# Expert stage: ScalarE places the biases in PSUM before the products and copies the output rows; VectorE clips straight from PSUM

## The edit

ScalarE copies the bias of a chunk from SBUF into that chunk's PSUM bank once the chunk before has been taken (`next_bias`, and `next_y` for Y), and full tiles accumulate on top of it without a start flag. VectorE's add of a full tile is gone, and its two clips read PSUM. ScalarE copies the full tile's output rows out of PSUM (`take_y`). The five bias loads of the next expert are issued by ScalarE at the head of `last` rather than between its steps. TensorE waits for `bias_set` ahead of each chunk. The low part of unit 13 moves from the end of `last` to the head of `first`. Half tiles keep their adds on VectorE. Before the first expert, TensorE writes each bank once (`set_banks`).

```diff
 def split_product(pe, out, high, low, short, w_high, w_low, ks, first, last, seeded=False):
...
+            def take_y(g):
+                act.wait_ge(s["y_ps"], g + 1)
+                act.activation(y_sb[:, :], Y[:, :], ACT.Copy).then_inc(s["y_taken"], 1)
+            def set_bias(c):
+                act.activation(GU[c][:, :], b_gu[:, c * BANK:(c + 1) * BANK], ACT.Copy).then_inc(s["bias_set"], 1)
+            def set_y():
+                act.activation(Y[:, :], b_d[:, :], ACT.Copy).then_inc(s["y_set"], 1)
+            def next_bias(g, c):
+                act.wait_ge(s["gu_taken"], g * GU_CHUNKS + (c + 2))
+                set_bias(c)
+            def next_y(g):
+                act.wait_ge(s["y_taken"], g + 2)
+                set_y()
...
             # ScalarE, last(i, g, n)
+                act.wait_ge(s["bias_set"], (g + 1) * GU_CHUNKS)
+                act.wait_ge(s["y_set"], g + 1)
+                for c in range(GU_CHUNKS):
+                    bias(n, c)
+                bias_down(n)
                 act.wait_ge(s["gu_ps"], g * GU_CHUNKS + 1)
                 high(n, 0)
                 tanh_of(g, 0)
-                bias(n, 0)
+                act.wait_ge(bg_in[0], n * 16 + 16)
+                next_bias(g, 0)
...
                 high(n, 8)
                 tanh_of(g, 3)
-                bias(n, 3)
                 a_high(g, 1)
+                act.wait_ge(bg_in[3], n * 16 + 16)
+                next_bias(g, 3)
                 high(n, 9)
                 high(n, 10)
                 x_high(g + 1)
...
                 for m in (12, 13, 14, 15):
                     high(n, m)
+                take_y(g)
                 store_last(i, g)
-                bias_down(n)
+                act.wait_ge(s["bd_in"], n * 16 + 16)
+                next_y(g)
...
             # VectorE, gates(e, g, c, n)
-                if n == P:
-                    ch.link(dve.tensor_tensor(pre[:, :], GU[c][:, :], b_gu[:, cols], ALU.add))
+                gate_in, up_in = halves_of(GU[c][:, :]) if n == P else (gate[0:n], up[0:n])
...
-                dve.tensor_scalar(gate[0:n], gate[0:n], LIMIT, None, ALU.min).then_inc(s["gate_ready"], 1)
-                ch.link(dve.tensor_scalar(up[0:n], up[0:n], LIMIT, -LIMIT, ALU.min, ALU.max))
+                dve.tensor_scalar(gate[0:n], gate_in, LIMIT, None, ALU.min).then_inc(s["gate_ready"], 1)
+                ch.link(dve.tensor_scalar(up[0:n], up_in, LIMIT, -LIMIT, ALU.min, ALU.max))
...
             # VectorE, end of last(e, g, n); first begins with low(i, FIRST_LOWS), FIRST_LOWS = 13
-                low(n, 12)
-                low(n, 13)
-                take_y(e, g)
+                for m in range(12, FIRST_LOWS):
+                    low(n, m)
+                end_links()
...
             # TensorE, tile(i, g)
-                        pe.wait_ge(s["gu_taken"], g * GU_CHUNKS + 1)
+                    pe.wait_ge(s["bias_set"], g * GU_CHUNKS + (c + 1))
...
-                pe.wait_ge(s["y_taken"], g + 1)
+                pe.wait_ge(s["y_set"], g + 1)
```

More of the change, by code:

```diff
@@ L1146, with split_product @@
 BF16 = mybir.dt.bfloat16
-def split_product(pe, out, high, low, short, w_high, w_low, ks, first, last):
+def split_product(pe, out, high, low, short, w_high, w_low, ks, first, last, seeded=False):
     for k in ks:
-        pe.matmul(out, high(k), w_high(k), start=(k == first), stop=False)
-        pe.matmul(out, low(k), w_high(k), start=False, stop=False)
+        pe.matmul(out, high(k), w_high(k), start=(k == first), stop=False, skip_group_check=seeded)
+        pe.matmul(out, low(k), w_high(k), start=False, stop=False, skip_group_check=seeded)
     for k in ks:
-        mm = pe.matmul(out, short(k), w_low(k), start=False, stop=(k == last))
+        mm = pe.matmul(out, short(k), w_low(k), start=False, stop=(k == last), skip_group_check=seeded)
     return mm
@@ L1194, in expert_phase @@
         by_groups = lambda x: x.rearrange("p k (q i) -> p k q i", i=SQUARE)
+        halves_of = lambda ap: [ap.rearrange("p (j two) -> p j two", two=2)[:, :, n] for n in range(2)]
         act_of = lambda c: acted[:, c * (BANK // 2):(c + 1) * (BANK // 2)]
@@ L1201, in expert_phase @@
         names = """ident_ready rows_free ids_free ids_seen x_turned x_hi_ready x_ready bg_in0 bg_in1 bg_in2
-            bg_in3 bd_in hi_done lo_done gu_ps gu_taken gate_ready tanh_ready acted_ready aT_ps a_hi_ready a_ready y_ps y_taken
+            bg_in3 bd_in hi_done lo_done gu_ps gu_taken gate_ready tanh_ready acted_ready aT_ps a_hi_ready a_ready y_ps y_taken bias_set y_set banks_set
             slots_made dve_chain pool_chain table_chain low_free""".split()
@@ L1391, in first @@
                 tanh_of(g, 1)
+                next_bias(g, 1)
                 high(i, 20)
@@ L1396, in first @@
                 a_high(g, 0)
+                next_bias(g, 2)
                 high(i, 23)
@@ L1407, in plain @@
                     tanh_of(g, c, n)
+                    if c < 2:
+                        next_bias(g, c)
                 a_high(g, 0, n)
+                next_bias(g, 2)
                 tanh_of(g, 3, n)
                 a_high(g, 1, n)
+                next_bias(g, 3)
                 a_high(g, 2, n)
@@ L1461, in last @@
                 tanh_of(g, 1)
-                bias(n, 1)
+                act.wait_ge(bg_in[1], n * 16 + 16)
+                next_bias(g, 1)
                 high(n, 4)
@@ L1467, in last @@
                 tanh_of(g, 2)
-                bias(n, 2)
                 high(n, 7)
                 a_high(g, 0)
+                act.wait_ge(bg_in[2], n * 16 + 16)
+                next_bias(g, 2)
                 act.wait_ge(s["gu_ps"], g * GU_CHUNKS + 4)
@@ L1488, in _ @@
                 act.wait_ge(s[f"pp_stored{n}"], 16 * len(range(n, TILES, PP_SLOTS)))
+            bias(0, 0)
             for m in range(4):
                 high(0, m)
-            bias(0, 0)
+            act.wait_ge(s["banks_set"], 1)
+            act.wait_ge(bg_in[0], 16)
+            set_bias(0)
             x_high(0)
@@ L1497, in _ @@
             bias_down(0)
-            for m in range(8, 16):
+            for c in range(1, GU_CHUNKS):
+                act.wait_ge(bg_in[c], 16)
+                set_bias(c)
+                high(0, c + 7)
+            for m in range(11, 16):
                 high(0, m)
+            act.wait_ge(s["bd_in"], 16)
+            set_y()
             experts(act, first, mid, last)
@@ L1536, in gates @@
                     dve.wait_ge(s["acted_ready"], g * GU_CHUNKS + c)
-                dve.wait_ge(bg_in[c], e * 16 + 16)
                 dve.wait_ge(s["gu_ps"], g * GU_CHUNKS + (c + 1))
                 cols = slice(c * BANK, (c + 1) * BANK)
-                if n == P:
-                    ch.link(dve.tensor_tensor(pre[:, :], GU[c][:, :], b_gu[:, cols], ALU.add))
-                else:
+                gate_in, up_in = halves_of(GU[c][:, :]) if n == P else (gate[0:n], up[0:n])
+                if n < P:
+                    dve.wait_ge(bg_in[c], e * 16 + 16)
                     ch.link(dve.tensor_tensor(pre[0:n, :], GU[c][n:P, :], b_gu[n:P, cols], ALU.add))
                     ch.link(dve.tensor_tensor(pre[0:n, :], GU[c][0:n, :], pre[0:n, :], ALU.add))
-                dve.tensor_scalar(gate[0:n], gate[0:n], LIMIT, None, ALU.min).then_inc(s["gate_ready"], 1)
-                ch.link(dve.tensor_scalar(up[0:n], up[0:n], LIMIT, -LIMIT, ALU.min, ALU.max))
+                dve.tensor_scalar(gate[0:n], gate_in, LIMIT, None, ALU.min).then_inc(s["gate_ready"], 1)
+                ch.link(dve.tensor_scalar(up[0:n], up_in, LIMIT, -LIMIT, ALU.min, ALU.max))
                 dve.sem_inc(s["gu_taken"], 1)
@@ L1552, in swiglu, with end_links, take_y @@
                 dve.scalar_tensor_tensor(act_of(c)[0:n], up[0:n], 1.0, gate[0:n], ALU.add, ALU.mult).then_inc(s["acted_ready"], 1)
[L1554 to L1557, removed]
+            def end_links():
+                assert ch.n == 2 * GU_CHUNKS, ch.n
+                dve.sem_inc(s["dve_chain"], EXPERT_LINKS - ch.n)
+            def take_y(e, g, n):
+                assert ch.n == EXPERT_LINKS - 1, ch.n
                 dve.wait_ge(s["bd_in"], e * 16 + 16)
                 dve.wait_ge(s["y_ps"], g + 1)
[L1560 to L1564, removed]
+                ch.link(dve.tensor_tensor(y_sb[0:n, :], Y[n:P, :], b_d[n:P, :], ALU.add))
+                dve.tensor_tensor(y_sb[0:n, :], Y[0:n, :], y_sb[0:n, :], ALU.add).then_inc(s["y_taken"], 1)
             def first(i, g):
+                low(i, FIRST_LOWS)
                 low(i, 14)
@@ L1590, in first @@
                 a_low(g, 2)
-                take_y(i, g)
+                end_links()
             def plain(e, g, n):
@@ L1724, in _ @@
             x_low(0)
-            for m in range(4, 14):
+            for m in range(4, FIRST_LOWS):
                 low(0, m)
@@ L1741, in product @@
                     return split_product(pe, out, lambda k: hl[:, k, 0, :], lambda k: hl[:, k, 1, :], lambda k: bf[:, k, :],
```

(11 more changed lines are left out.)

## The computation

```python
gu = lax.ragged_dot(xs, w_gu, group_sizes) + b_gu[sorted_e]
gate = jnp.minimum(gu[:, ::2], SWIGLU_LIMIT)
up = jnp.clip(gu[:, 1::2], -SWIGLU_LIMIT, SWIGLU_LIMIT)
act = (up + 1.0) * (gate * jax.nn.sigmoid(SWIGLU_ALPHA * gate))
y = lax.ragged_dot(act.astype(w_down.dtype), w_down, group_sizes) + b_down[sorted_e]
```

## The kernel as it stood

| quantity | value |
|---|---|
| median of 3 runs | 5181.77 us (5178.63 to 5181.9) |
| profiled execution | 5181.73 us, its span 5180.1 us |
| TensorE matmul, whole span | 4944.9 us, 95% |
| VectorE, whole span | 3505.3 us, 68% |
| ScalarE, whole span | 2426.8 us, 47% |
| 1300 to 3500 us (experts): TensorE / VectorE / ScalarE busy | 2131.59 / 1710.31 / 1126.91 us of 2200 |

### One profiled run, no edit

One profiled execution on the slowest core, in us unless ns is written; L12 is line 12 of the kernel. 1 busy time (PEld: TensorE's weight loads), 2 busy tenths in 40 slices (PEclk: granted clock), 3 DMA queues, 4 the chain that ended last, 5 costly groups with the idle time before them and its releaser, 6 DMA issues. The chain is left out here.

```text
span 5180.1 us, 79665 instructions
## 1 busy us (share of the span) xinstructions
PE 4944.9 (95%) x25109; PEld 3380.2 (65%) x25110; DVE 3505.3 (68%) x6916; ACT 2426.8 (47%) x3847; POOL 954.1 (18%) x1237
## 2 busy tenths in 40 slices
PE   7999999799999999999999999989999899999899
PEld 4666666466666666666666666656666677777466
DVE  5545445578787878777777787775557666666277
ACT  4222222445454545555555555533333567777254
POOL 0000000121212221111111111211010099600000
PEclk9999999899999999999999999999999999999999
DMA  8767777656564657777777777744442500000333
GB/s 278 257 232 252 240 251 236 244 174 212 161 221 160 218 172 237 239 229 234 236 235 234 245 242 240 241 168 140 141 145 89 184 6 7 7 9 7 139 117 105
DMA packets 435343, 930.40 MB, mean 180 GB/s; under 512 B 69264, under 2 KB 85584, under 8 KB 434384
## 3 DMA queue, kind: packets, MB, share of 16 engines
q1 hardware_dynamic: 364256, 766.79, 44.4%
q10 hardware_dynamic: 35328, 87.57, 5.1%
q0 software_dynamic: 35584, 73.72, 4.6%
HBM read 777.36 MB, written 152.67 MB: 180 GB/s over the span
## 5 line engine op out<-in xcount | busy, mean ns | idle before, releaser
L1353 ACT ACTIVATE w_hi<-stage 128x1024 fp32r<-128x1024 f32 (+1 forms) x800 | 797.8, 1017 | 624.1 <-PE GU L1155 353.0
L1513 DVE TENSOR_TENSOR w_lo_gate<-stage,w_hi 128x1024 bf16<-128x1024 f32 (+1 forms) x800 | 927.1, 1175 | 139.2 <-ACT w_hi L1353 80.9
L1152 PE MATMUL GU<-w_hi,x_hl 128*128 128x512 f32 x2048 | 855.9, 418 | 24.2 <-DVE x_hl L1518 19.7
L1153 PE MATMUL GU<-w_hi,x_hl 128*128 128x512 f32 x2048 | 803.1, 392 | 0.0
L1308 POOL DMA_INDIRECT h<-hn,ids x304 | 306.7, 1009 | 1438.3 <-DVE x_hl L1518 1331.7
L1152 PE MATMUL Y<-w_hi,a_hl 128*128 128x512 f32 x1024 | 459.1, 448 | 42.4 <-DVE a_hl L1528 42.4
L1155 PE MATMUL GU<-w_lo_gate,x_bf 128*128 128x512 bf16 x2048 | 498.0, 381 | 0.0
L1152 PEld LDWEIGHTS GU<-w_hi,x_hl 128*128 128x128 f32 x2048 | 386.7, 189 | 130.5 <-issue 25.2
L1153 PEld LDWEIGHTS GU<-w_hi,x_hl 128*128 128x128 f32 x2048 | 386.9, 189 | 78.9
L1153 PE MATMUL Y<-w_hi,a_hl 128*128 128x512 f32 x1024 | 403.2, 394 | 0.0
L1359 ACT ACTIVATE h<-pre 128x256 f32<-128x256 f32 (+1 forms) x304 | 132.0, 434 | 464.8 <-DVE pre L1545 279.8
(11 more groups left out here) (657 smaller groups left out, 9907.0 us busy)
## 6 DMA issues: line engine op xcount, KB each, us to landing
stage<-in_expert_w_gate_up_dram SPq DMA_DIRECT2D x512, 512.0 KB, 5.0
stage<-in_expert_w_down_dram SPq DMA_DIRECT2D x224, 512.0 KB, 7.2
stage<-w_in_lo SPq DMA_DIRECT2D x150, 512.0 KB, 5.2
stage<-in_w_out_dram SPq DMA_DIRECT2D x67, 512.0 KB, 4.4
expert_rows<-zero_y SPq DMA_DIRECT2D x64, 512.0 KB, 6.7
stage<-w_out_rows SPq DMA_DIRECT2D x64, 512.0 KB, 4.4
b_gu<-in_expert_b_gate_up_dram ACTq DMA_DIRECT2D x128, 256.0 KB, 4.8
expert_rows<-h ACTq DMA_DIRECT2D x64, 512.0 KB, 4.1
```

The costliest lines, as they stand in the source:

```text
L1152: pe.matmul(out, high(k), w_high(k), start=(k == first), stop=False)
L1153: pe.matmul(out, low(k), w_high(k), start=False, stop=False)
L1353: act.activation(w_hi[:, c, ks, :], staged, ACT.Copy).then_inc(s["hi_done"], 1)
L1513: dve.tensor_tensor(w_lo[:, c, ks, :], staged, w_hi[:, c, ks, :], ALU.subtract).then_inc(s["lo_done"], 1)
```

## Measured

The edit cost 1.3% of the run time.

The changed kernel takes 5248.68 us (median of 4 runs, 5244.31 to 5251.62) against 5180.52 us for the kernel before (5178.63 to 5181.9). The ratio is 1.013, with a 95% interval of 1.0114 to 1.0146: it is slower by 68 us. The profiled execution has a span of 5246.2 us against 5180.1 us.

What follows compares the result with a forecast made beforehand. TensorE was taken to bound the expert stage, so only its waits could be won: 5182 us, less 11 for the last tiles, plus 3 behind half tiles and 1 at the start, gives 5175 us, range 5148 to 5202.

Steps and rivals of the forecast that it cites:

- TensorE bounds the stage and only its waits can be won: Expert stage: TensorE's products are untouched, so only its waiting time can be won, nearly all one wait per last tile.
- The bound of 42 us for the gain: Most that can be won: TensorE's wait for the last a_hl part, 1.37 us each over 31 last tiles.
- 0.35 us won for each last tile, 11 us: Last tiles with a following expert: the last a_hl part comes some 0.35 us earlier, 31 times, 11 us.
- ScalarE fits or overruns by 2 to 4 us at the head: Head of each last tile: row copy, Y setting and five load issues against 6.16 us idle; fits or overruns 2-4 us.
- the four adds saved, 2.7 us, take up most of that before the fourth chunk: VectorE in last tiles: four saved adds, 2.7 us, take up most of ScalarE's overrun before the fourth chunk.
- 3 us for the half tiles: Where a half tile went before, some 10 experts: 0.3 us lost each, 3 us in all.
- The idle 6.16 us: ScalarE's idle time at the head of a last tile, until 1772.27, with the store at 1769.30 inside it.
- The saving set against it: VectorE, last tile: a 0.68 us add saved in each of four chunks, 2.7 us, set against ScalarE's late start.
- Following the last part of a_hl alone: Gain and loss per last tile were counted from when a_hl's last part comes, where nearly all TensorE waiting lies.
- The strongest way to the other side: ScalarE's late start not caught up: last a_hl part 0.7 us later in 31 tiles, 5204 us; slower by over 0.2%: 0.26.
- 1 us lost at the start of the stage and little won at its end: Stage ends: the first bias copies cost 1 us at the start; the output copy at the end wins little.
- the estimate of the forecast (0.6 and 1.1 us): ScalarE's copies into PSUM: a chunk's bias copy about 0.6 us, setting Y 1.1 us.

## Afterwards

### Why the prediction was wrong

The forecast was 5175 us, slightly faster; the time is 5248.7 us. The main cause is the late start of ScalarE in each expert's last tile: the change issues the five bias loads of the next expert together at the head of that tile, ScalarE begins to round the next weights 3.8 us later than before (9.7 instead of 5.9 us after the tile's first product; 11.1 us behind a half tile), VectorE, whose low parts of these weights need the rounding, stands behind it, and TensorE waits for the last part of the split activation (a_hl). This costs 72 us in the 31 last tiles that have a following expert. With the same loads issued one by one through the tile, and the bias copies a chunk later, the kernel took 5164.6 us; with the loads left out, 5164.0 us; and the kernel before took 5310.7 us with such loads put at the head and the rest of its work as it was. TensorE's clock is not the cause: its granted clock is 1.00 in 26 of the change's 31 last tiles, and in the other 5 the slower stretch fell into a wait.

- **TensorE bounds the stage and only its waits can be won: right.** The first tiles of the experts, in which it hardly waits, take 33.96 and 33.95 us. The bound of 42 us for the gain was never tested by a kernel that got near it.
- **0.35 us won for each last tile, 11 us: right, but only with the loads placed elsewhere.** The predicted mechanism was that VectorE loses four adds but stays tied to ScalarE's rounding behind the fourth chunk. With the loads issued one by one and the copies a chunk later, VectorE waited 0.34 us for that rounding in one tile, last tiles fell from 35.09 to 34.67 us on average, 0.42 us each, 13 us in all, and TensorE's last wait in a tile from 1.34 to 0.89 us.
- **ScalarE fits or overruns by 2 to 4 us at the head, and "the four adds saved, 2.7 us, take up most of that before the fourth chunk": this step failed.** The sum put nothing in for it except 3 us for the half tiles. The forecast built the head from two copies of 1.1 us and five issues of 0.7 us, 5.7 us in all; from the start of the row copy to the first rounding it took 9.3 us. The copy that sets Y costs nothing there: without it the first load was issued at the same 4.92 us. What runs is the instruction stream: 3.0 us from the store to the first load, in which the program has a branch and table reads and which the forecast had left out, and then 1.06 us from each load to the next. The overrun was 3.8 us, at the upper end of the range, and 5.2 us behind a half tile. The idle 6.16 us with which the forecast compared the head is from a tile behind a half tile and begins ahead of the tile's first product; behind a first tile the rows can be copied from 0.38 us on, so 5.5 us were free.
- **The saving set against it was too large.** A chunk saves VectorE 0.47 us and not 0.68 us: from its first operation to the start of the low part behind it it took 1.44 us before (add and two clips) and 0.97 us after (two clips). The add's 0.69 us are gone, but the clips, which now read PSUM, take 0.42 us where they took 0.29 to 0.30 us. On average over the 20 last tiles behind a first tile, the low part behind the first chunk came 3.5 us late, behind the second 3.1 us, the third 2.6 us and the fourth 1.8 us. So 1.7 us were made good and not 2.7 us. The last part of a_hl came 1.84 us late, and the tile grew by 1.85 us.
- **Following the last part of a_hl alone was right.** VectorE being 2.6 us late in the middle of the tile also holds TensorE there, whose first down product starts 1.5 us later. But this adds nothing to the tile: from the last part of a_hl to the next tile it takes 3.14 us on average before and after.
- **The strongest way to the other side was the right one, at a third of its size.** It was named as 0.7 us for each last tile, 22 us; it was 2.3 us on average, 72 us. That half tiles would cost 0.3 us each was too low as well: a last tile behind one takes 3.2 us more, though the half tile itself takes 0.2 us less.
- **1 us lost at the start of the stage and little won at its end:** the start won 1 to 2 us and the end 2.6 us.

What remains when the loss is cut by degrees fits the same cause. With the table read once for the five loads, the kernel took 5183.3 us; on average the first rounding came at 7.52 us and the tiles took 34.74 us: 1.6 us of lateness are made good by what VectorE saves. In tiles behind a half tile it came at 8.85 us and they took 36.14 us; in the change itself 9.72 us goes with 36.94 us and 11.07 us with 38.29 us. Beyond 1.6 us of lateness, each further microsecond costs about one.

The Trainium skill ("Perfetto Trace Analysis", Optimizing Scalar/DVE Operations) gives VectorE's access overhead as about 60 ns on SBUF and 125 ns on PSUM, and says that profiled latency has about twice that. By this a clip that moves to PSUM should grow by an estimated 130 ns; the trace agrees, with 420 ns against 298 ns for one clip and 416 ns against 290 ns for the other.

### What to carry to other kernels

Before moving work to the head of a stage, lay out the instruction stream of the engine that issues it, from its last necessary act to the first operation that somebody else waits for: DMA issues with a computed address, table reads and branches are in it, while copies may run beside it. An engine with a low busy share (ScalarE 47% here) has slack only at certain places; a saving on one engine helps only as long as its in-order partner is on time. A load that is issued late needs its landing time ahead of the first operation in the same queue that waits for it, or it stops everything behind it. Before the time of a run is put down to the order of its work, its granted clock should be compared with that of the other run: with the loads issued one by one and the bias copies not moved, the kernel took 5273.3 us, and the clock made up some 43 us of the profiled execution.

### What the hardware showed beyond that

- Reading the expert's number from a table in SBUF ahead of each load costs ScalarE's stream 0.55 us (1.06 us from issue to issue with it, 0.51 us with one read for all five), though the issue alone shows as 0.34 us. Such reads are in no busy time.
- The page of the changed kernel gives 3.3 us as the median from issue to landing of the bias loads, all issued at the head of the tile; in the kernel before, which issues them within the tile, among the weight loads, the median is 4.8 us. With the loads issued one by one in the changed kernel, one bias copy started only 4.9 us after its load's issue.
- With the loads issued one by one and the bias copies not moved, TensorE's granted clock fell to 0.50 for some 3 us behind the last wait of 27 of 31 last tiles. In one of them TensorE had stood for 2.63 us before it. In the changed kernel, with 1.60 us of waiting at the same place, it fell there in none. A fall ahead of another wait cost nothing: with the loads put at the head of the kernel before, the last tiles behind a first tile took 38.5 us with it and without it.
- ScalarE copies 128x512 from SBUF to PSUM in 0.58 to 0.60 us and 128x1024 in 1.03 us, as fast as the estimate of the forecast (0.6 and 1.1 us).
